# Rotary, gates, affine steps and token copies placed beside other work; the opening's loads issued later

**Profiler page.** One profiled execution on the slowest core, in us unless ns is written; L12 is line 12 of the kernel. 1 busy time (PEld: TensorE's weight loads), 2 busy tenths in 40 slices (PEclk: granted clock), 3 DMA queues, 4 the chain that ended last, 5 costly groups with the idle time before them and its releaser, 6 DMA issues. The chain is left out here.

```text
span 2636.5 us, 31771 instructions
## 1 busy us (share of the span) xinstructions
PE 2026.7 (77%) x12959; PEld 1112.6 (42%) x12959; DVE 697.2 (26%) x1856; ACT 407.2 (15%) x751; POOL 81.8 (3%) x87
## 2 busy tenths in 40 slices
PE   2976997768699999999379967777777464658785
PEld 1854474547433333333365732322222343535553
DVE  0155026862201010101425430000000335441112
ACT  1123113521100000000205210000000213111110
POOL 0000000000000000000100000000000000001111
PEclk7988998989699999999788979999999686769998
DMA  8210239951399999999420139999999320229996
GB/s 287 64 33 17 80 134 385 357 210 64 135 379 366 392 381 397 381 402 389 170 87 1 49 151 421 420 421 420 420 419 409 114 80 1 80 103 412 399 405 260
DMA packets 178348, 665.44 MB, mean 252 GB/s; under 512 B 19948, under 2 KB 63761, under 8 KB 141332
## 3 DMA queue, kind: packets, MB, share of 16 engines
q1 hardware_dynamic: 163128, 625.49, 61.1%
q0 software_dynamic: 10944, 23.09, 2.4%
q10 hardware_dynamic: 4124, 14.72, 1.4%
HBM read 653.78 MB, written 26.23 MB: 258 GB/s over the span
## 5 line engine op out<-in xcount | busy, mean ns | idle before, releaser
L2080 PE MATMUL PS<-ring,AREA 128*64 128x512 f32 x1792 | 414.6, 604 | 127.4 <-DMA ring<-moe_w_down_in 40.2
L1821 PE MATMUL PS<-ring,AREA 128*32 128x512 f32 x4608 | 511.3, 599 | 0.7 <-DMA ring<-moe_w_up_in 0.7
L132 PE MATMUL PS<-ring,AREA 128*128 128x256 f32 (+2 forms) x1496 | 334.0, 386 | 10.0 <-PEq L88 10.0
L132 PEld LDWEIGHTS PS<-ring,AREA 128*128 128x128 f32 x1496 | 286.8, 193 | 55.9 <-issue 17.3
L2080 PEld LDWEIGHTS PS<-ring,AREA 128*64 128x64 f32 x1792 | 142.4, 138 | 362.9 <-issue 345.0
L1821 PEld LDWEIGHTS PS<-ring,AREA 128*32 128x32 f32 x4608 | 145.2, 111 | 329.3 <-issue 323.4
L530 PE MATMUL PS<-IDENT,AREA 128*128 128x128 f32 (+1 forms) x286 | 60.0, 400 | 187.7 <-PEq L88 187.7
L2093 PE MATMUL PS<-ring,AREA 128*64 128x256 f32 x1024 | 119.9, 388 | 22.7 <-DMA ring<-w_gate_in 14.0
L530 PEld LDWEIGHTS PS<-IDENT,AREA 128*128 128x128 f32 (+1 forms) x286 | 54.8, 214 | 193.0 <-issue 192.5
L132 PE MATMUL PS<-AREA 128*64 128x128 f32 (+5 forms) x616 | 126.2, 366 | 5.9 <-ACT AREA L768 3.1
L132 PE MATMUL PS<-AREA,ring 128*128 128x512 f32 (+1 forms) x336 | 118.5, 516 | 14.6 <-PEq L88 14.6
(11 more groups left out here) (336 smaller groups left out, 1632.5 us busy)
## 6 DMA issues: line engine op xcount, KB each, us to landing
ring<-moe_w_gate_in SPq DMA_DIRECT2D x128, 1024.0 KB, 8.6
ring<-moe_w_up_in SPq DMA_DIRECT2D x128, 1024.0 KB, 9.9
ring<-moe_w_down_in SPq DMA_DIRECT2D x128, 1024.0 KB, 8.7
ring<-ada_w_in SPq DMA_DIRECT2D x48, 1024.0 KB, 10.4
ring<-w_gate_in SPq DMA_DIRECT2D x32, 1024.0 KB, 9.8
ring<-w_up_in SPq DMA_DIRECT2D x32, 1024.0 KB, 10.3
ring<-w_down_in SPq DMA_DIRECT2D x32, 1024.0 KB, 10.2
ring<-w_ada_in SPq DMA_DIRECT2D x24, 1024.0 KB, 8.4
```

Source lines behind the costliest of these rows:

```text
L132: ins = pe.matmul(out, left, right, start=first and i == 0, stop=last and i == len(pairs) - 1, skip_group_check=True)
L1821: ins = pe.matmul(K.PS[32 * j:32 * j + 32, bank, :], left[:, k, b * P + 32 * j:b * P + 32 * j + 32], w[i // 2][:, i % 2, half * 512:half * ...
L2080: ins = pe.matmul(K.PS[i * C:i * C + C, first_bank + half, :], left[:, (2 * c + k) * P + i * C:(2 * c + k) * P + i * C + C], pair[i][:, k, ...
```

**Old kernel.**

| of the profiled execution before | |
|---|---|
| its time, us | 2638.27 |
| span, us | 2636.5 |
| TensorE matmul busy, us | 2026.7 (77%) |
| VectorE busy, us | 697.2 (26%) |
| ScalarE busy, us | 407.2 (15%) |
| mean granted TensorE clock | 0.90 |
| DMA, HBM read, MB | 653.78 |
| MATMUL of the first experts (L1821), us | 511.3 |
| MATMUL of the later experts (L2080), us | 414.6, idle before it for DMA 40.2 |

**Task.**

```python
def rms_norm(x, g):
    xf = x.astype(F32)
    y = xf * lax.rsqrt(jnp.mean(xf * xf, axis=-1, keepdims=True) + EPS)
    return (y * g.astype(F32)).astype(x.dtype)
...
def _rotate_half(x):
    x1, x2 = jnp.split(x, 2, axis=-1)
    return jnp.concatenate([-x2, x1], axis=-1)

def apply_axial_rope(x, cos, sin):
    xr, xc = jnp.split(x, 2, axis=-1)
    xrot = jnp.concatenate([_rotate_half(xr), _rotate_half(xc)], axis=-1)
    return (x * cos[None, :, None, :] + xrot * sin[None, :, None, :]).astype(x.dtype)
...
def routed_moe(h2d, router_w, router_b, w_gate, w_up, w_down):
    n_tok, d_ = h2d.shape
    aff = jax.nn.sigmoid(jnp.dot(h2d, router_w).astype(F32))
    sel = (aff + router_b.astype(F32)).reshape(n_tok, N_GROUPS, EXPERTS_PER_GROUP)
    group_score = jnp.sum(lax.top_k(sel, TOP_K)[0], axis=-1)
    grp = jnp.argmax(group_score, axis=-1)
    ...
    xb = x_pad[row_tok].reshape(n_blocks, MOE_BLOCK, d_)

    def expert_block(args):
        xblk, e = args
        hid = jax.nn.silu(xblk @ w_gate[e]) * (xblk @ w_up[e])
        return hid @ w_down[e]
...
    for layer in range(DEPTH):
        last = layer == DEPTH - 1
        w_ada, b_ada = ada_w[layer], ada_b[layer]
        mod = (jax.nn.silu(c) @ w_ada + b_ada)[:, None, :]
        mod_c = (jax.nn.silu(c_ctx) @ w_ada + b_ada)[None, None, :]
        sh1, sc1, g1, sh2, sc2, g2 = jnp.split(mod, 6, axis=-1)
        csh1, csc1, cg1, csh2, csc2, cg2 = jnp.split(mod_c, 6, axis=-1)
        h = rms_norm(x, norm_mix_g[layer]) * (1.0 + sc1) + sh1
        hc = rms_norm(xc, norm_mix_g[layer]) * (1.0 + csc1) + csh1
```

**Modification.**

`project` takes several pieces of work beside it. The axial rotary is no phase any more: VectorE does it after its drains in the two projections, and ScalarE drains the last chunks alone (in the window attention both chunks of k, v). The sync part of the opening issues two chunks; the transposes after it two more; the projection after that four, then the constants, then the rest. The affine step of three of the four modulations is done by VectorE inside an earlier stage. Both gate spreads of the first layer run beside a normalise, their diagonals and copies on ScalarE. The token-major copy goes from the logits' phase to the route phase, its copies from VectorE to ScalarE.

```diff
@@ -144,13 +144,17 @@
     with K.phase(name) as block:
         @block.sync
         def _(sp):
+            for b in beside:
+                if "sync" in b:
+                    b["sync"](sp)
             K.feed(sp, n_chunks)
 
         @block.tensor
         def _(pe):
             for c in range(n_chunks):
-                if beside and c == beside["at"]:
-                    beside["tensor"](pe)
+                for b in beside:
+                    if c == b["at"] and "tensor" in b:
+                        b["tensor"](pe)
                 w = K.take(pe)
                 for o in range(outs):
                     j = c * outs + o
@@ -177,6 +183,9 @@
         @block.vector
         def _(v):
             drains(v, "v")
+            for b in beside:
+                if b["at"] == n_chunks and "vector" in b:
+                    b["vector"](v)
 
         @block.scalar
         def _(act):
@@ -271,6 +280,11 @@
     less, exps = K.counted("logits_ready"), K.counted("exponentials_ready")
     tiles = -(-K.n_rows // P)
 
+    def sync(sp):
+        K.feed(sp, 4)
+        for dst, src in K.rest:
+            sp.dma_start(dst, src).then_inc(K.rest_loaded, 16)
+
     def tensor(pe):
         pe.wait_ge(K.rest_loaded, 16 * len(K.rest))
         for t in range(1, tiles):
@@ -398,9 +412,7 @@
     with K.phase("modulation; norm of the tokens") as block:
         @block.sync
         def _(sp):
-            K.feed(sp, M.n)
-            for dst, src in K.rest:
-                sp.dma_start(dst, src).then_inc(K.rest_loaded, 16)
+            K.feed(sp, 2)
 
         @block.tensor
         def _(pe):
@@ -438,30 +450,36 @@
                 M.place(v, u)
 
 
-def modulation(K, layer, bias, gains, sections=(0, 6)):
-
-    K.MOD, n = K.MODS[layer], (2, 2, 1)[layer]
+def settle_modulation(K, v, layer, bias, gains, sections=(0, 6)):
+
+    MOD, n = K.MODS[layer], (2, 2, 1)[layer]
     own = K.counted("vector_step")
     a, b = 8 * sections[0], 8 * sections[1]
+    offset = K.col(bias, b - a, a).rearrange("p (f o) -> p f o", o=1).to_broadcast([P, b - a, n])
+    v.tensor_tensor(MOD[:, a:b, :], MOD[:, a:b, :], offset, ALU.add).then_inc(own.sem, own.up())
+    v.wait_ge(own.sem, own.last())
+    for i, (sec, gain) in enumerate(((1, gains[0]), (4, gains[1]))):
+        if not sections[0] <= sec < sections[1]:
+            continue
+        for s in range(n):
+            ins = v.tensor_scalar(K.AFF[:, i, :, s], MOD[:, 8 * sec:8 * sec + 8, s], 1.0, None, ALU.add)
+            ins.then_inc(own.sem, own.up())
+            v.wait_ge(own.sem, own.last())
...
+def modulation(K, layer, bias, gains, sections=(0, 6)):
+
+    K.MOD = K.MODS[layer]
     with K.phase("affine") as block:
         @block.vector
         def _(v):
...
+            settle_modulation(K, v, layer, bias, gains, sections)
+
+
+def normalise(K, tiles, width, source, scaled, groups=1, beside=None):
 
 
 
@@ -495,8 +513,13 @@
                     r = K.STAT[:, i * groups:(i + 1) * groups].rearrange("p (g o) -> p g o", o=1)
                     v.tensor_tensor(scaled(t), source(t), r.to_broadcast([P, groups, width]), ALU.mult)
 
+        if beside:
+            block.tensor(beside["tensor"])
+
         @block.scalar
         def _(act):
+            if beside:
+                beside["scalar"](act)
             if groups == 1:
                 for i, t in enumerate(tiles):
 
@@ -577,7 +604,7 @@
                          K.AFF[:, which, k, s:s + 1], K.MOD[:, shift + k, s:s + 1])
         return ins
 
-    turn(K, tiles, KT, lambda t, k: K.YN[:, t, k * P:k * P + P], drain)
+    turn(K, tiles, KT, lambda t, k: K.YN[:, t, k * P:k * P + P], drain, feed=2 if normed else 0)
 
 
 def spread(K, source, out):
@@ -605,10 +632,38 @@
                     ins.then_inc(own.sem, own.up())
 
 
-def gated_residual(K, tiles, YT, section):
+def spread_beside(K, section, streams, scratch, banks):
+
+    diag, done = K.counted("gate_diagonals"), K.counted("gate_rows")
+    scratch = scratch.rearrange("p a n -> p (a n)")
+
+    def tensor(pe):
+        for s in streams:
+            for k in range(KT):
+                n = s * KT + k
+                pe.wait_ge(diag.sem, diag.at(n + 1))
+                ins = pe.matmul(K.PS[:, banks[2 * s + k // 4], (k % 4) * P:(k % 4) * P + P], K.ONES[:, :],
+                                scratch[:, n * P:n * P + P], start=True, stop=True, skip_group_check=True)
+                if k % 4 == 3:
+                    ins.then_inc(done.sem, done.up())
+
+    def scalar(act):
+        for s in streams:
+            for k in range(KT):
+                n = s * KT + k
+                act.activation(scratch[:, n * P:n * P + P], K.IDENT[:, :], ACT.Copy,
+                               scale=K.MOD[:, 8 * section + k, s:s + 1]).then_inc(diag.sem, diag.up())
+        for b in range(2 * len(streams)):
+            act.wait_ge(done.sem, done.at(b + 1))
+            act.activation(K.GB[:, b // 2, (b % 2) * 512:(b % 2) * 512 + 512], K.PS[:, banks[b], :], ACT.Copy)
+
+    return {"tensor": tensor, "scalar": scalar}
+
+
+def gated_residual(K, tiles, YT, section, spread_before=False):
 
     streams = (0, 1) if len(tiles) == 4 else (0,)
-    for s in streams:
+    for s in () if spread_before else streams:
         spread(K, lambda k, s=s: K.MOD[:, 8 * section + k, s:s + 1], K.GB[:, s, :])
     own = K.counted("vector_step")
 
@@ -806,28 +861,32 @@
                 v.wait_ge(own.sem, own.last())
 
 
-def axial(K, tiles, x, heads):
+def axial(K, v, tiles, x, heads):
 
     own = K.counted("vector_step")
-    with K.phase("axial rotary") as block:
-        @block.vector
-        def _(v):
-            for t in tiles:
...
+    for t in tiles:
...
+def wait_drained(K, eng, uses, banks):
+
+    for j in uses:
+        s = K.counted(f"bank_{j % banks}_drained")
+        eng.wait_ge(s.sem, s.at(j // banks + 1))
 
 
 def turned_output(K, tiles, n, source, gain, dst):
@@ -848,9 +907,13 @@
         dst = TM[:, t, c * 256:c * 256 + 256] if c < 4 else VA[:, t, (c - 4) * 256:(c - 3) * 256]
         return copy(K, eng, dst, bank[:, 0:CHUNK_COLS])
 
-    project(K, "differential q, k, v", 6, 4, product, drain, engine=lambda c, o: "va"[o % 2], banks=7,
-            beside=other_constants(K))
-    axial(K, LAT, lambda t: TM[:, t, :], 16)
+    def turned_by_place(v):
+        wait_drained(K, v, [4 * c + t for c in range(4) for t in LAT], 7)
+        axial(K, v, LAT, lambda t: TM[:, t, :], 16)
+
+    project(K, "differential q, k, v", 6, 4, product, drain,
+            engine=lambda c, o: "va"[o % 2] if c < 4 else "a", banks=7,
+            beside=(other_constants(K), {"at": 6, "vector": turned_by_place}))
     turn(K, (0, 1, 2, 3), 8, lambda t, k: TM[:, t, k * P:k * P + P],
          lambda eng, bank, k: copy(K, eng, QK[:, k, :], bank))
     units = []
@@ -1099,6 +1162,7 @@
 
             v.memset(K.HA[:, :, :], 0.0).then_inc(own.sem, own.up())
             v.wait_ge(own.sem, own.last())
+            settle_modulation(K, v, 0, "ada_b0", ("mix0", "ffn0"), (2, 6))
             def difference(n):
                 b, l = rounds[n]
                 if l < 0:
@@ -1224,7 +1288,8 @@
             outputs(pe, 3)
 
     heads = lambda t: K.OUTB[:, t, :].rearrange("p (h w) -> p h w", h=4)
-    normalise(K, (0, 1, 2, 3), P, heads, heads, groups=4)
+    normalise(K, (0, 1, 2, 3), P, heads, heads, groups=4,
+              beside=spread_beside(K, 2, (0, 1), K.AREA[:, 20:24, :], (0, 1, 2, 3)))
     with K.phase("output gate") as block:
         @block.vector
         def _(v):
@@ -1253,10 +1318,13 @@
 
     project(K, "latents' q", 4, 2, lambda pe, w, bank, c, o: product(pe, w, bank, o + 2), drain_q,
             engine=lambda c, o: "va"[o % 2])
+    def turned_by_place(v):
+        axial(K, v, LAT, lambda t: row(2 * t), 16)
+        wait_drained(K, v, LAT, 8)
+        axial(K, v, LAT, lambda t: K.LF[:, t, :], 8)
+
     project(K, "k, v", 2, 4, lambda pe, w, bank, c, o: product(pe, w, bank, o), drain_kv,
-            engine=lambda c, o: "va"[o % 2])
-    axial(K, LAT, lambda t: row(2 * t), 16)
-    axial(K, LAT, lambda t: K.LF[:, t, :], 8)
+            engine=lambda c, o: "a", beside=({"at": 2, "vector": turned_by_place},))
     turn(K, LAT, 8, lambda t, k: row(2 * t)[:, k * P:k * P + P],
          lambda eng, bank, k: copy(K, eng, QT[:, k, 0:256], bank[:, 0:256]))
     turn(K, (0, 1, 2, 3), 4, lambda t, g: K.LF[:, t, g * P:g * P + P],
@@ -1569,6 +1637,11 @@
         def _(act):
             ins = act.activation(aff, K.PS[:, 0, 0:NT * 16].rearrange("p (t e) -> p t e", t=NT), ACT.Sigmoid)
             ins.then_inc(exps.sem, exps.up())
+            write_rows(act)
+
+        @block.tensor
+        def _(pe):
+            turn_back(pe)
 
         @block.vector
         def _(v):
@@ -1611,6 +1684,12 @@
 
                 act.wait_ge(less.sem, less.at(t + 1))
                 act.activation(K.RT[:, 0:36], K.RT[:, 0:36], ACT.Exp).then_inc(exps.sem, exps.up())
+                if t == 0:
+                    write_rows(act)
+
```

(100 more changed lines are left out.)

**After the run.** The kernel now needs 2.7% less time.

The changed kernel takes 2562.24 us (median of 4 runs, 2555.73 to 2564.33), the kernel before 2629.79 us beside it: a ratio of 0.9731, 95% interval 0.9704 to 0.9758 (the two medians alone divide to 0.9743, inside the interval). The profiled span fell from 2636.5 to 2562.5 us, 74.0 us. That is 6.4 us more than the 67.6 between the medians, because the profiled execution of the kernel before (2638.27) lies 8.5 us above its median and that of the changed one (2564.33) 2.1 us. The mean granted TensorE clock rose from 0.900 to 0.911.

What follows compares the result with a forecast made beforehand. Bound by a chain of barrier-separated stages, so time taken from serial stages reaches the end undiminished: 26 + 25 + 8 + 3 + 8.6 = about 71 us, 2632 - 71 = 2561; taken as 2562, range 2550 to 2584 us.

Steps and rivals of the forecast that it cites:

- Opening: Stage before the first affine step: with two chunks and no constants it closes at 36, saving 26 us.
- Rotary: Rotary stages of 10.2 and 16.1 us, VectorE alone: done beside the projections before them, saving 9.5 and 15.5 us.
- Gates: Stretch of 11.1 us before the output projection: it goes, the normalise's root comes 3 later, 8 us saved.
- Affine steps: Two other affine stages go, an estimated 4 us saved; settling costs VectorE 1 us elsewhere.
- Token copies: Before the logits of three expert stages: copies hide beside routing, except 2 us in the first; saves 2, 3.3, 3.3 us.
- The other side: Later constants delay first projection 10 us, lower TensorE clock through first experts costs 70 us: 2641 us; slower 0.02.

**Why the prediction was right in sum, and which of its steps missed.**

**The main cause of the measured 67.6 us** (2629.79 to 2562.24) is two kinds of wait at the barriers: the opening, in which all other engines waited 26.2 us for the SP queue to issue weight chunks and then constants that nobody needed yet, and the two rotary stages, in which TensorE waited 9.7 and 15.7 us for VectorE. With the opening put back alone the kernel took 2585.86 us, 23.6 more; with the rotary stages put back alone 2592.07 us, 29.8 more. Together that is 53 of the 67.6 us. Timeline of the kernel before, the SP queue in the opening:

```profile
20.64 20.75 SPq L106 DMA_DIRECT2D ring<-even_w_in_in  x6
41.43 1.11 SPq L403 DMA_DIRECT2D AREA<-ada_b_in  x1
```

VectorE was done at 35.8 us; the chunks were issued until 41.4 and the constants from there to 61.7, so 20 of the 26 us are the constants'.

**Opening: right, with the end of the path open.** The forecast was that the opening's stage, left with two chunks to issue and no constants, closes at 36 and that all 26 us reach the end, since a serial stage leaves the ring full and DMA idle. The affine step began at 35.96 instead of 62.20. With the opening put back alone the distance was still 24.6 us at the logits of the second experts; the trace ended 19.9 us behind, and the medians lie 23.6 apart. The constants, issued until 71.6 beside the first projection, were there when the transposes at 86.6 wanted them.

**Rotary: the stages right, the time behind them left out.** The forecast was that VectorE turns the queries and keys beside the projections, which takes 9.5 and 15.5 us out of the path; measured were 9.7 and 15.7. The sum had no term for what TensorE's pause does to its next work. Before, after 10.2 us without work, the 32 transposes in layer 0 ran at a granted clock of 0.56 (1.2 GHz for most of them) in 6.4 us. Now they follow a full projection, at 1.00 (2.4 GHz) in 3.7 us. With the transposes of the window attention that is 6.1 us more. When the rotary was put back but TensorE transposed the identity meanwhile, these stretches kept the 1.00 and the short times, although the stages lasted 25.4 us longer: it is TensorE's pause, not the rotary or a transfer. By the Trainium skill, TensorE: Matmul & The Clock Gate, What's actually happening, a gate grants half or full clock by how busy the engine was recently; for these transposes the traces agree, 0.57 behind the pause and 1.00 without it.

**Gates: right in kind, low by 1.6.** The 11.1 us between the turned outputs and the output projection held an affine step and two spreads of a gate. The forecast was that they go and that the root in the normalise comes 3 us later, which leaves 8. The stretch after the root fell by 11.6 us and the root came 2.0 us later, so 9.6 net. Timelines around the root, first of the kernel before, then of the changed one, VectorE's wait in the brackets:

```profile
561.34 1.28 ACT L508 ACT_TABLE_LOAD   x1 [4.24 <-PEq L88]
567.38 0.21 ACT L508 ACTIVATE STAT<-STAT 128x16 f32<-128x16 f32 x1 [4.75 <-DVE STAT L485]
567.63 0.25 DVE L488 RECIPROCAL STAT<-STAT 128x16 f32<-128x16 f32 x1 [0.28 <-ACT STAT L508]
...
530.72 1.28 ACT L531 ACT_TABLE_LOAD   x1
532.02 0.22 ACT L531 ACTIVATE STAT<-STAT 128x16 f32<-128x16 f32 x1
532.26 0.25 DVE L506 RECIPROCAL STAT<-STAT 128x16 f32<-128x16 f32 x1 [2.27 <-ACT STAT L531]
```

Of the 2.27 us that VectorE waits, 1.28 are the table of the root: before, ScalarE had nothing else to do and loaded it at 561.34, six microseconds ahead of the root at 567.38. Now it comes behind the diagonals and copies, on the path. No kernel put the gates or the affine steps back alone; both are read from the two traces. The Trainium skill, ScalarE: Activation LUTs, What ACT_TABLE_LOAD costs, gives about 1283 ns for the load itself; the row agrees.

**Affine steps: close.** Two more affine stages were forecast to give 4 us, and doing their work elsewhere to cost 1. The two stages that held them are 2.6 and 2.3 us shorter, and the scan that took over the affine step of the first layer is 0.8 us longer (122.8 and 123.6 us), so 4.1 net.

**Token copies: the term that missed.** Forecast were 2 + 3.3 + 3.3 = 8.6 us, by taking the transposes of the token-major copy (3.7 us in the first expert stage) out of the path, hiding them beside the routing and leaving the logits as long as they were. (In the first stage 3.7 less the 2 expected to stick out is 1.7, counted as 2.) Measured were 0.0, 2.5 and 0.6, in sum 3.1. The routing of the first stage hid the copies nearly as forecast, 0.7 us sticking out where 2 were expected. But the logits behind the barrier are narrow matmuls, and in the first stage the 32 transposes in front stood right ahead of them: 9.64 us at a granted clock of 0.73 before, 12.65 us at 0.55 now. In the two later stages 4.0 and 4.2 us became 5.0 and 7.0. With the copies put back alone the logits took 9.68, 3.94 and 4.24 us again, and the kernel 2564.95 us, only 2.7 more. So the transposes in front do shorten the logits; that they do it by keeping the clock up is read from these rows and was not tested by itself.

**The sum.** The forecast of 2562 us stands beside 2562.24 by chance. Against the forecast 70.6 us the stages in the traces gave 75.3: 6.1 us of clock behind the rotary that it had not counted, 1.9 more in the two affine stages than the net 3 forecast, 1.6 from the gates and 0.6 from opening and rotary, against 5.5 us less from the copies. The other stages, the scan's 0.8 among them, took back 1.3. The medians fell by only 67.6 us, as the profiled execution of the kernel before was a long one, and the kernel before took 2629.8 us this time and not 2632. Single stages that the change doesn't touch differ by up to 2.5 us between the two traces (222.1 and 224.6 us in the third block), and by up to 7.5 us among all the kernels that ran.

**The other side** did not come. It was that the later constants hold up the first projection by 10 us and that a lower clock in the first experts costs 70, a figure for which no row stood. The projection lost nothing (83.52 us busy of 83.60), and with fewer pauses the first experts kept their clock (0.95 before, 0.96 after, over some 596 us).

**What to carry to other kernels.**

A stage between barriers lasts as long as its slowest queue, and a queue that only issues transfers counts as well: look at when the last issue ends, not only at busy engines. Work taken out from in front of a matmul stage should be costed together with what stands behind it: if it was TensorE's pause, its removal gives clock as well (6.1 us on 25.4 here); if it was TensorE's own wide work, the narrow matmuls behind may take longer at a lower clock without it (5.5 of the forecast 8.6 us did not come here). When side work is hung in front of a function on ScalarE that needs another table, put the table load ahead of the side work, or expect it on the path. That reordering itself was not tried here.

**What the runs showed of the hardware that was not expected.**

The granted clock fell while TensorE's rows stood back to back. Stretches in the first logits of the changed kernel, 16-column matmuls throughout (the second number of a row is its length in us; then for each engine its busy time and count of instructions, and last the granted clock):

```profile
core 0: us, PE busy (x) PEld busy (x) DVE busy (x) ACT busy (x) POOL busy (x), PEclk, DMA share, GB/s
613.20:614.60 1.40, 0.01 (x1) 0.04 (x1) 0.58 (x3) 1.02 (x2) 0.05 (x1) 1.00 0.00 0
614.60:617.00 2.40, 2.40 (x17) 2.40 (x18) 0.86 (x9) 0.00 (x0) 0.91 (x1) 0.76 0.17 68
617.00:619.00 2.00, 2.00 (x12) 2.00 (x11) 0.00 (x0) 0.00 (x0) 0.00 (x0) 0.50 0.99 397
...
623.00:625.00 2.00, 2.00 (x11) 2.00 (x11) 0.00 (x0) 0.00 (x0) 0.00 (x0) 0.50 0.02 8
625.00:627.20 2.20, 2.20 (x11) 2.13 (x10) 0.00 (x0) 0.00 (x0) 0.00 (x0) 0.50 0.00 0
```

The granted clock is 1.00 in the gap at the barrier, behind 32 wide transposes (of 128 columns), falls within the first 2.4 us of logits and stays at 0.50 to their end, though matmuls are busy all the time; 11 to 12 start in 2 us. It does so with DMA at 0.99 and at 0.02 alike. In the kernel before, with 32 more wide transposes directly in front, the first logits kept 1.00 for some 4 us (20 starts in 2 us) before they fell to 0.50 as well. What makes it fall there was not tested. So a busy share of 100% in the profile does not mean that TensorE will be granted its full clock.
